# RWKV-7 scan: rate keys and keys in one stationary, solutions and values in one tile, last block level on the right-hand side

**Trace summary.** The page is one execution under the profiler, slowest core; times in us unless marked ns, Lnnn a source line. Parts: engine busy times, 40 slices in busy tenths (PEclk is TensorE's granted clock), DMA queues, the critical chain, the costliest instruction groups (busy, mean ns, idle before and its releaser), DMA issues.

```text
span 3035.3 us, 74569 instructions
## 1 busy us (share of the span) xinstructions
PE 2890.8 (95%) x30385; PEld 2739.4 (90%) x30385; DVE 1541.5 (51%) x2144; ACT 1051.5 (35%) x2059; POOL 1335.8 (44%) x981
## 2 busy tenths in 40 slices
PE   6998999998989899999998999989999999899998
PEld 6998999997978777899997899879999899799998
DVE  3435666128358884666603151476650444566612
ACT  4224333225454342433323443243332422433322
POOL 3443444442435564344443263434444344354443
PEclk8999999999999999999999899999999999899999
DMA  7544333543310014333344313433334443233332
GB/s 268 165 153 160 92 91 91 166 131 130 118 43 18 4 25 126 122 91 91 101 154 157 98 56 118 157 124 91 91 112 149 163 127 91 59 96 89 92 90 85
DMA packets 465625, 332.67 MB, mean 110 GB/s; under 512 B 19914, under 2 KB 435608, under 8 KB 465122
## 3 DMA queue, kind: packets, MB, share of 16 engines
q1 hardware_dynamic: 461400, 325.24, 34.5%
q10 hardware_dynamic: 4010, 4.22, 0.6%
HBM read 319.62 MB, written 10.20 MB: 109 GB/s over the span
## 4 chain that ended last, share of the span: by engine, by line
PE 57%; issue 4%; DVE 4%; POOL 3%; ACT 2%; DMA 1%; SPq 0%; POOLq 0%; ACTq 0%; DVEq 0%
PE banks L1638 33%; PE banks L1646 16%; POOL ct L895 2%; PE banks L2097 1%; PE banks L1599 1%; DVE h L2622 1%; PE banks L1944 1%; DVE proj L2566 1%; PE banks L1661 1%; POOL mmt L886 0%; PE banks L1732 0%; DMA s_state<-in_state_wkv_b_dram 0%; ACT conv L1074 0%; POOL mmt L888 0%; PE banks L2291 0%
## 5 line engine op out<-in xcount | busy, mean ns | idle before, releaser
L766 POOL TENSOR_TENSOR w_lo<-w_raw,w_hi 128x1024 fp32r<-128x1024 f32 x395 | 1007.3, 2551 | 1115.7 <-ACT w_hi L975 1095.7
L1638 PE MATMUL banks<-u_hi,w_hi 128*128 128x260 f32 x4064 | 836.8, 287 | 13.9 <-ACT w_hi L975 9.4
L1638 PE MATMUL banks<-u_lo,w_hi 128*128 128x260 f32 x4064 | 827.4, 285 | 0.0
L1638 PEld LDWEIGHTS banks<-u_hi,w_hi 128*128 128x128 f32 x4064 | 629.4, 190 | 27.1 <-issue 15.2
L1638 PEld LDWEIGHTS banks<-u_lo,w_hi 128*128 128x128 f32 x4064 | 632.1, 190 | 1.8
L975 ACT ACTIVATE w_hi<-w_raw 128x1024 fp32r<-128x1024 f32 x402 | 424.8, 1057 | 456.5 <-PE banks L1646 290.1
L1646 PE MATMUL banks<-u_hi,w_lo 128*128 128x260 f32 x4064 | 528.5, 283 | 0.0
L1646 PEld LDWEIGHTS banks<-u_hi,w_lo 128*128 128x128 f32 x4064 | 502.5, 187 | 1.8
L1638 PE MATMUL banks<-hid_hi,w_hi 128*128 128x260 f32 x1664 | 336.3, 283 | 0.0
L1638 PE MATMUL banks<-hid_lo,w_hi 128*128 128x260 f32 x1664 | 335.2, 283 | 0.0
L3069 DVE TENSOR_TENSOR csb<-proj 128x520 f32 (+1 forms) x42 | 30.3, 722 | 470.8 <-ACT proj L1042 470.8
(11 more groups left out here) (461 smaller groups left out, 3903.9 us busy)
## 6 DMA issues: line engine op xcount, KB each, us to landing
w_raw<-in_ffn_w_up_dram SPq DMA_DIRECT2D x176, 512.0 KB, 3.6
ada_raw<-in_ada_w_dram SPq DMA_DIRECT2D x96, 512.0 KB, 4.8
w_raw<-in_ffn_w_down_dram SPq DMA_DIRECT2D x64, 448.0 KB, 3.8
w_raw<-in_sconv_w_in_dram SPq DMA_DIRECT2D x48, 512.0 KB, 5.3
ada_ahead<-in_ada_w_dram SPq DMA_DIRECT2D x36, 512.0 KB, 7.6
ada_ahead_down<-in_ada_w_dram SPq DMA_DIRECT2D x36, 512.0 KB, 6.4
w_raw<-in_ffn_w_down_dram SPq DMA_DIRECT2D x32, 512.0 KB, 4.1
ada_pro<-in_ada_w_dram SPq DMA_DIRECT2D x6, 2048.0 KB, 20.3
```

The lines of the kernel that those rows point to most:

```text
L766: pool.tensor_tensor(w_lo[:, s, :, :], w_raw[:, s, :, :], w_hi[:, s, :, :].bitcast(F32), ALU.subtract).then_inc(lo_done, 1)
L1638: pe.matmul(tile_ps[slot][half][0:width, 0:HALF], w_hi[:, s, k, 0:width], x[:, k0 + k, half * HALF:(half + 1) * HALF], start=start and k = ...
```

**Starting point.**

| what | before |
|---|---|
| time, median of 3 runs | 3038.78 us (3034.55 to 3040.66) |
| span of the profiled execution | 3035.3 us |
| PE busy in the span | 2890.8 us (95%) |
| DVE busy | 1541.5 us (51%) |
| POOL busy | 1335.8 us (44%) |
| ACT busy | 1051.5 us (35%) |
| masks `ct` of the scan, first and last start | 911.2 and 1124.4 us |

**Reference program.**

```python
def step(S, inp):
    r_t, w_t, k_t, v_t, kk_t, a_t = inp
    sa = jnp.einsum('bhvk,bhk->bhv', S, -kk_t)
    S = (S * w_t[:, :, None, :] + sa[..., None] * (kk_t * a_t)[:, :, None, :]
         + v_t[..., None] * k_t[:, :, None, :])
    return S, jnp.einsum('bhvk,bhk->bhv', S, r_t)
S, y = lax.scan(step, S0, (r, decay, k, v, kk, a))
```

**Modification.** B and K of a pair of heads now lie in one tile, `BKB` = B, K, B. One matmul with a stationary of 64 rows and 128 columns (B and K for the first head, K and B for the second) gives both kinds of scores of one head against `ZR`, 192 columns wide. The keys turned to rows land in 128 partitions (`kt`), and the solution of a head lies in the same 128-row tile as its values (`uv`): outputs and state products become one matmul with 128 rows where they were two with 64. The unmasked rate scores are copied out by ACT (`rates`), where before DVE wrote them with the mask into `sc`.

The last level (block size 32) is no longer applied to the inverse. The inverse of the two 32-blocks is applied to the right-hand side, its result is copied to `t1`, multiplied with the off-diagonal block `ct_last`, added to the right-hand side, and the inverse is applied again. The state is updated as (state + products) x decay in two wide instructions. The numbers that semaphores are waited for follow from four levels. The diff, cut to its core:

```diff
-    for nm, at_ in (("B", (big_off + 6144, w_raw_at + 26624)[q]), ("K", o + 3072), ("Em", o + 4096)):
-        d[nm] = at(f"bd_{nm}{q}", [P, 4, HD], F32, at_)
+    d["BKB"] = at(f"bd_BKB{q}", [P, 4, 3 * HD], F32, (o + 3072, w_raw_at + 19456)[q])
+    d["K"] = d["BKB"][:, :, HD:2 * HD]
+    d["Em"] = at(f"bd_Em{q}", [P, 4, HD], F32, (o + 6144, w_raw_at + 22528)[q])
-st_end = at("st_end", [P, 4, HD], F32, big_off + 5 * 1024)
-sc = [at(f"sc{q}", [P, 4, SCW], F32, w_raw_at + q * 5120) for q in range(2)]
+ct_last = at("ct_last", [P, 4, HD], F32, w_raw_at + 27648)
+sc = [at(f"sc{q}", [P, 4, 2, SCW], F32, w_raw_at + q * 4096) for q in range(2)]
+rates = [at(f"rates{q}", [P, 4, 2, HD], F32, o) for q, o in enumerate((w_raw_at + 8192, std_at))]
-tok = [at(f"tok{q}", [P, 4, 3 * HD], F32, w_raw_at + o) for q, o in enumerate((14336, 23552))]
-rhs_sb = at("rhs_sb", [P, 4, HD], F32, w_raw_at + 17408)
-uu = at("uu", [P, 4, HD], F32, w_raw_at + 18432)
+kt = [at(f"kt{q}", [P, 4, 2, HD], F32, w_raw_at + o) for q, o in enumerate((14336, 23552))]
+uv = [at(f"uv{q}", [P, 4, 2, HD], F32, w_raw_at + o) for q, o in enumerate((16384, 25600))]
+rhs_sb = at("rhs_sb", [P, 4, HD], F32, w_raw_at + 18432)
...
 elif p["kind"] == "rwkv":
     def first_inverse(w, q, g):
-        pool.wait_ge(scores_masked, 4 * w + 2 * g + 2)
+        pool.wait_ge(tok_ready, 6 * w + 2 * g + 2)
-        pool.tensor_tensor(inv, sc[q][:, gs, 0:HD], pairs, ALU.mult).then_inc(inv_masked, 1)
+        pool.tensor_tensor(inv, rates[q][:, gs, 1, :], pairs, ALU.mult).then_inc(inv_masked, 1)
-            pool.wait_ge(t1_mm, 10 * w + 2 * lvl + g - 1)
+            pool.wait_ge(t1_mm, 2 * NLV * w + 2 * lvl + g - 1)
-        pool.tensor_tensor(ct[:, 2 * g:2 * g + 2, :], sc[q][:, 2 * g:2 * g + 2, HD:2 * HD], m,
+        pool.tensor_tensor(ct[:, 2 * g:2 * g + 2, :], rates[q][:, 2 * g:2 * g + 2, 0, :], m,
-    def scan_step(w, q, one_more=True):
-        for lvl in range(1, len(LEVELS)):
-            if one_more and lvl == len(LEVELS) - 1:
-                first_inverse(w + 1, 1 - q, 0)
+    def last_block(w, q, first):
+        if not first:
+            pool.wait_ge(u_mm, 3 * w)
+        m = head_up[:, NLV + 1, :].unsqueeze(1).to_broadcast([P, 4, HD])
+        pool.tensor_tensor(ct_last[:, :, :], rates[q][:, :, 0, :], m, ALU.mult).then_inc(ct_last_ready, 1)
+    def scan_step(w, q, one_more=True, first=False):
+        for lvl in range(1, NLV):
+        last_block(w, q, first)
+            first_inverse(w + 1, 1 - q, 0)
...
-def keys_out(w, q, i):
-    act.wait_ge(scores_masked, 4 * w + i + 1)
-    act.activation(tok[q][:, i, 0:2 * HD], bank[4 + (i + 1) % 4][:, SCW:SCW + 2 * HD], ACT.Copy)\
-       .then_inc(tok_ready, 1)
+def scores_out(w, q, n):
+    j, hh = n // 2, n % 2
+    pair, b, rs = slice(2 * j, 2 * j + 2), bank[4 + (n + 1) % 4], slice((1 - hh) * HD, (2 - hh) * HD)
+    act.wait_ge(scores_masked, 4 * w + n + 1)
+    act.activation(rates[q][rs, pair, :, :],
+                   b[rs, :].rearrange("p (i x t) -> p i x t", i=2, x=4)[:, :, ::3, :], ACT.Copy)
+    act.activation(kt[q][:, pair, hh, :], b[:, :].rearrange("p (i x t) -> p i x t", i=2, x=4)[:, :, 2, :],
+                   ACT.Copy).then_inc(tok_ready, 1)
 def values_out(w, q):
     act.wait_ge(tok_done, 2 * w + 1)
-    act.activation(tok[q][:, :, 2 * HD:3 * HD], bank[4][:, 0:4 * HD].rearrange("p (i t) -> p i t", i=4),
-                   ACT.Copy).then_inc(tok_ready, 1)
+    for hh in range(2):
+        rs = slice(hh * HD, (hh + 1) * HD)
+        ins = act.activation(uv[q][rs, :, hh, :], bank[4][rs, 0:4 * HD].rearrange("p (i t) -> p i t", i=4),
+                             ACT.Copy)
+    ins.then_inc(tok_ready, 1)
 def turned_inverse(w, q):
...
+def block_solution_out(w):
+    act.wait_ge(u_mm, 3 * w + 1)
+    act.activation(t1[:, :, :], bank[5][:, 0:4 * HD].rearrange("p (i t) -> p i t", i=4), ACT.Copy)\
+       .then_inc(uu_ready, 1)
+def solution_out(w, q):
+    act.wait_ge(u_mm, 3 * w + 3)
+    for hh in range(2):
+        rs = slice((1 - hh) * HD, (2 - hh) * HD)
+        ins = act.activation(uv[q][rs, :, hh, :], bank[5][rs, 0:4 * HD].rearrange("p (i t) -> p i t", i=4),
+                             ACT.Copy)
+    ins.then_inc(uu_ready, 1)
-    for lvl in range(1, len(LEVELS)):
+    for lvl in range(1, NLV):
...
-            keys_out(w + 1, 1 - q, lvl - 1)
+            scores_out(w + 1, 1 - q, lvl - 1)
-            for k in range(2 * lvl - 2, 2 * lvl):
+            for k in ((0, 1, 2), (3, 4, 5), (6, 7))[lvl - 1]:
-            if lvl == 4:
+            if lvl == NLV - 1:
+    block_solution_out(w)
+        scores_out(w + 1, 1 - q, 3)
-    act.wait_ge(u_mm, w + 1)
-    act.activation(uu[:, :, :], bank[5][:, 0:4 * HD].rearrange("p (i t) -> p i t", i=4), ACT.Copy)\
-       .then_inc(uu_ready, 1)
+    solution_out(w, q)
-for i in range(4):
-    keys_out(0, 0, i)
+for n in range(4):
+    scores_out(0, 0, n)
...
-def thirds(o, j):
-    return o[:, HD:7 * HD].rearrange("p (n two t) -> p n two t", two=2, t=HD)[:, :, j, :]
-def scores_among(w, q, i):
-    b, o = bd[q], bank[4 + (i + 1) % 4]
-    if i == 0:
+def scores_of(q, n, e):
+    b, i, rs = bd[q], 2 * (n // 2) + e, heads[n % 2]
+    of = b["BKB"][rs, i, (HD, 0)[n % 2]:(3 * HD, 2 * HD)[n % 2]]
+    return pe.matmul(bank[4 + (n + 1) % 4][:, 4 * HD * e:4 * HD * e + 3 * HD], of, b["ZR"][rs, i, :],
+                     start=True, stop=True)
+def scores_among(w, q, n):
+    b, rs = bd[q], heads[n % 2]
+    if n == 0:
         pe.wait_ge(bd_ready, w + 1)
-    both(lambda rs: o[rs, 0:HD], lambda rs: b["ZR"][rs, i, 0:HD], lambda rs: b["B"][rs, i, :])
-    both(lambda rs: thirds(o, 0)[rs], lambda rs: b["B"][rs, i, :], lambda rs: b["ZR"][rs, i, :])
-def scores_of_keys(w, q, i):
-    b, o = bd[q], bank[4 + (i + 1) % 4]
-    both(lambda rs: thirds(o, 1)[rs], lambda rs: b["K"][rs, i, :],
-         lambda rs: b["ZR"][rs, i, :]).then_inc(sc_done, 1)
-def turn(src, bk):
-    for i in range(4):
-        mm = both(lambda rs: bank[bk][rs, i * HD:(i + 1) * HD], lambda rs: src(rs, i),
-                  lambda rs: ident[rs, rs])
-    mm.then_inc(tok_done, 1)
+    for e in range(2):
+        i = 2 * (n // 2) + e
+        pe.matmul(bank[4 + (n + 1) % 4][far(rs), 4 * HD * e + 3 * HD:4 * HD * (e + 1)],
+                  b["ZR"][rs, i, 0:HD], b["BKB"][rs, i, 0:HD], start=True, stop=True)
+    scores_of(q, n, 0)
+def scores_of_keys(w, q, n):
+    scores_of(q, n, 1).then_inc(sc_done, 1)
 def turn_inverse(w, q):
...
-turn(lambda rs, i: rw_v[rs, 4 * q + i, HD * c:HD * (c + 1)], 4)
+for i in range(4):
+    mm = both(lambda rs: bank[4][rs, i * HD:(i + 1) * HD],
+              lambda rs: rw_v[rs, 4 * q + i, HD * c:HD * (c + 1)], lambda rs: ident[rs, rs])
+mm.then_inc(tok_done, 1)
...
     b = bd[q]
     for i in parts:
-        o = lambda rs: bank[4][far(rs), i * HD:(i + 1) * HD]
+        o = lambda rs: bank[4][rs, i * HD:(i + 1) * HD]
         both(o, lambda rs: b["ZR"][rs, i, 0:HD], lambda rs: rw_ST[rs, 4 * q + i, :], True, False)
-        mm = both(o, lambda rs: sc[q][rs, i, 2 * HD:3 * HD], lambda rs: tok[q][rs, i, 2 * HD:3 * HD],
-                  False, True)
+        mm = both(o, lambda rs: sc[q][rs, i, rs.start // HD, 0:HD],
+                  lambda rs: uv[q][rs, i, rs.start // HD, :], False, True)
     return mm
 def outputs_of_past(q, parts):
     for i in parts:
         o = lambda rs: bank[6][rs, i * HD:(i + 1) * HD]
-        both(o, lambda rs: rw_ST[rs, 4 * q + i, :], lambda rs: bd[q]["ZR"][rs, i, HD:2 * HD],
-             i == 0, False)
-        mm = both(o, lambda rs: tok[q][rs, i, 2 * HD:3 * HD], lambda rs: sc[q][rs, i, 4 * HD:5 * HD],
-                  False, False)
+        mm = both(o, lambda rs: rw_ST[rs, 4 * q + i, :], lambda rs: bd[q]["ZR"][rs, i, HD:2 * HD],
+                  i == 0, False)
     return mm
 def outputs_of_solution(w, q):
-    pe.wait_ge(uu_ready, w + 1)
+    pe.wait_ge(uu_ready, 2 * w + 2)
     for i in range(4):
-        mm = both(lambda rs: bank[6][rs, i * HD:(i + 1) * HD], lambda rs: uu[rs, i, :],
-                  lambda rs: sc[q][rs, i, 3 * HD:4 * HD], False, i == 3)
+        mm = both(lambda rs: bank[6][rs, i * HD:(i + 1) * HD], lambda rs: uv[q][:, i, rs.start // HD, :],
+                  lambda rs: sc[q][:, i, rs.start // HD, HD:2 * HD], False, i == 3)
     mm.then_inc(y_mm, 1)
 def state_products(q):
     for i in range(4):
-        o = lambda rs: bank[7][rs, i * HD:(i + 1) * HD]
-        both(o, lambda rs: tok[q][rs, i, 0:HD], lambda rs: uu[rs, i, :], True, False)
-        mm = both(o, lambda rs: tok[q][rs, i, HD:2 * HD], lambda rs: tok[q][rs, i, 2 * HD:3 * HD], False, True)
+        mm = both(lambda rs: bank[7][rs, i * HD:(i + 1) * HD], lambda rs: kt[q][:, i, rs.start // HD, :],
+                  lambda rs: uv[q][:, i, rs.start // HD, :])
     mm.then_inc(st_mm, 1)
+def solutions(q):
+    for i in range(4):
+        mm = both(lambda rs: bank[5][rs, i * HD:(i + 1) * HD], lambda rs: mmt[q][far(rs), i, HD:2 * HD],
```

(111 more changed lines are left out.)

**Effect.** Run time went up by 1.0%.

The changed kernel takes 3069.26 us (3068.74 to 3070.50), against 3037.5 us before: a ratio of 1.0105, interval 1.0093 to 1.0117. That is 32 us slower. The forecast was 3042 us, with slower as the likeliest of the three outcomes (chance 0.43), so it leaned the right way; the size was missed, as the range ended at 3055 us.

The account below looks back on a forecast made before the run. It took a chain hopping between engines at every block level to bound the scan, TensorE and VectorE having little slack. Near +0.3 us a half-step, times sixteen, gave +5 us on 3038.78 us: 3042 us, between 3024 and 3055.

Parts of the forecast that it names:

- Stacked scores fill all columns and no longer overlap the products of the other diagonal, +0.4 us a half-step: TensorE in the RWKV scan: stacked scores fill all array columns, losing overlap with the other diagonal's products, +0.4 us a half-step.
- The first products of the next half-step end 0.3 us later though a level is gone: Scan tail: GpSimd's masks, queued behind late ScalarE copies, start near 992.3 instead of 991.6, delaying next first products 0.3 us.
- the saved level: Scan inverse: one level of five goes, with two GpSimd masks of 600 ns and one round of about 2.1 us.
- the chain of solution, copy, product and add: Behind level 3 of the scan: these stand in series, nothing for TensorE to do in between, about 2 us.
- the inverse masked from a late copy: Scan tail: next half-step's inverse is masked from a ScalarE copy, the last queued behind the block solution's copy.
- The copy of the solution is two, +0.3 us; halved state products, -0.5 us: Scan half-step: two copies of the solution cost +0.3 us; state products with half the matmuls give 0.5 us back.
- The sum: Per scan half-step: +0.1 to +0.6 us, near +0.3, times sixteen +5 us, each term uncertain by as much.
- the score term: TensorE in the scan: stacked scores no longer overlap the other diagonal's products, +0.4 us a half-step.
- The other side: Rival in the scan: VectorE, busy 82%, sets the pace; 16 x 0.8 = 13 us less, 3026 us; faster by over 0.2%: 0.32.

**Why the prediction leaned the right way and missed the size.**

The main cause is the shape of the score matmuls. With the 128-column stationary split into two of 64 columns, and all the rest of the change kept, the kernel took 3033.43 us instead of 3069.26 (3037.91 before the change, on the same chip). Stacking alone, with the last level put back into the inverse, took 3072.3 us; the last level alone, with nothing stacked, 3033.45 us. Nor was it the order of the heads: with four of the eight stacked matmuls of a half-step issued behind each other, the two halves of the rows in turn, they overlapped in pairs, but TensorE then waited for VectorE and the kernel took 3072.72 us.

- **"Stacked scores fill all columns and no longer overlap the products of the other diagonal, +0.4 us a half-step."** This is the step that failed, by its size: it measured about +2.2 us. The mechanism was named, but the 0.4 us were given without a working, and nothing was put down for changing between the shapes. In the trace a single stacked matmul holds TensorE 0.52 us, two behind each other 0.85 us: each run of them costs 0.19 us more than its work, seven times in a half-step, 1.3 us together, and nothing of the 64x64 shape starts meanwhile, not even on the rows that are free. The short score matmuls, now behind each other, cost another 0.8 us. Scores went from about 3.1 to 5.3 us a half-step, and the mean half-step from 13.51 to 15.66 us, 30 us over fourteen half-steps. By the Trainium skill, TensorEngine Tiling (Array Packing), section Key Properties, a change of tiling mode drains TensorE; the trace agrees, with 0.19 us at each entry.
- **The start of the scan was not in the sum at all.** The eight first stacked matmuls fall where the granted clock is 0.50 (1.2 GHz), two of them take 1.58 us, and the first outputs come 7.5 us later, at 936.61 us. With the stationaries split the first outputs came at 929.33 us, against 929.14 before the change.
- **"The first products of the next half-step end 0.3 us later though a level is gone."** The 0.3 us did not come, but the saved level did not show either. From the copy of level 3's products to these first products it was 5.25 us in the half-step that the prediction read (988.45 to 993.70), and 3.8 to 5.6 us, 4.7 in the mean, over the first fourteen half-steps. It is 5.28 us in every half-step now (991.19 to 996.47), with two entries of stacked matmuls inside it, and 4.6 us with the stationaries split. So the chain of solution, copy, product and add, and the inverse masked from a late copy, eat up about what the level saved. The kernel with the last level alone moved agrees: ratio 0.999, interval 0.9979 to 1.0002.
- **"The copy of the solution is two, +0.3 us; halved state products, -0.5 us."** The copy went from 0.39 to 0.77 us. State products went from 0.93 us to 0.57, which is 0.36 less: eight matmuls of 128 rows and 64 columns where there were sixteen of 64 rows. Both terms were off by about 0.1 us.
- **The sum.** The four terms named (0.3, 0.4 and 0.3 us more, 0.5 less) add up to +0.5 us a half-step, or +8 us; "near +0.3" and +5 us do not follow from them. The slip is small beside the 1.8 us by which the score term was short.
- **The other side, "VectorE sets the pace, and its 0.8 us less comes through, 3026 us", did not come.** VectorE did become freer (72% busy instead of 82%). With the stationary split it was still freer than before the change, busy 134.1 of 168 us (926 to 1094 us) against 144.1, about 0.7 us less a half-step, and yet the half-step was 13.64 us against 13.51. VectorE's sum of work was not what set the pace.
- The last half-step, in which no scores are made, went from 12.90 to 10.93 us. There the rest of the change gave 2.0 us, where no scores fill the gaps; with the last level alone moved it took 11.29 us.

What remains open: why the granted clock stayed lower at the start. It was 0.50 from 910 to 920 us in all three kernels with stacked matmuls, and 0.78 or more there in the three without. One of these three is the split kernel, which issues the same work in the same order, so the shape of the stationary makes the difference; through what, no run shows. Nor is it shown why the split kernel is 4.5 us faster than the one before. Their scans are equally long (201.83 and 202.00 us between first and last outputs); in the traced executions the difference lies behind the scan, 1896.0 and 1904.2 us to the end of the span, though the traced execution of the split kernel was its fastest (3029.27 us).

**What to carry to other kernels.**

When matmuls of a quarter of the array run four at a time, fewer and larger ones are no saving by themselves: count the time for which each shape keeps the others out, and each change from one shape to another. If a stacked tile is wanted for its layout, it can still be issued in quarters into the same places, as here, at no measured cost. And when work is taken off one engine, look first for the chain that passes through it: a busy share of 82% did not make VectorE the limit.

**What was not expected of the hardware.**

- A 64x128 matmul among 64x64 ones costs 0.19 us beyond its 0.33 us and lets none of them run beside it, also on the other 64 rows.
- Two 64x128 matmuls on different rows do run side by side: with four issued in turn between the two halves of the rows, all four took 0.85 us, the time of two on the same rows.
- Two 64x64 matmuls that share their 64 rows and differ in columns run side by side as well: in the split kernel the first records of such a pair start 0.05 us apart.
